# Reordering a slab load, a gate load and a memory normalisation in a one-core hybrid decoder step

**Trace summary.** One profiled execution on the slowest core, in us unless ns is written; L12 is line 12 of the kernel. 1 busy time (PEld: TensorE's weight loads), 2 busy tenths in 40 slices (PEclk: granted clock), 3 DMA queues, 4 the chain that ended last, 5 costly groups with the idle time before them and its releaser, 6 DMA issues.

```text
span 3392.6 us, 54577 instructions
## 1 busy us (share of the span) xinstructions
PE 3256.2 (96%) x21087; PEld 3135.5 (92%) x21087; DVE 1699.9 (50%) x2648; ACT 1016.4 (30%) x2224; POOL 981.1 (29%) x438
## 2 busy tenths in 40 slices
PE   8899999999999999999999899999899999999998
PEld 6899999999899999999999779999679999999998
DVE  5766566666310169888888834230343332223233
ACT  5344334444311135444454522121321101001010
POOL 3221222221122222222221102224334444444442
PEclk9999999999999999999999999999879999999999
DMA  4111011111222223333333473313231111111111
GB/s 138 46 52 45 23 46 44 50 44 40 87 75 87 87 57 108 96 88 107 93 92 110 137 240 125 118 44 106 106 118 39 55 41 47 48 46 47 47 47 66
DMA packets 342884, 262.25 MB, mean 77 GB/s; under 512 B 14108, under 2 KB 320997, under 8 KB 342693
## 3 DMA queue, kind: packets, MB, share of 16 engines
q1 hardware_dynamic: 326974, 241.00, 23.4%
q10 hardware_dynamic: 15792, 19.60, 1.6%
HBM read 214.15 MB, written 46.88 MB: 77 GB/s over the span
## 4 chain that ended last, share of the span: by engine, by line
PE 75%; DVE 15%; issue 4%; ACT 2%; DMA 2%; POOL 1%; DVEq 0%; SPq 0%; ACTq 0%; POOLq 0%; another core or an unknown queue 0%
PE psum L1540 9%; PE psum L1542 9%; PE psum L1541 9%; PE psum L1076 8%; PE psum L1078 8%; PE psum L1077 8%; PE psum L1210 4%; PE psum L1386 2%; PE psum L1388 2%; PE psum L1387 2%; PE psum L1346 1%; DVE arena L2312 1%; PE psum L1436 1%; PE psum L1201 1%; DVE arena L2800 1%
## 5 line engine op out<-in xcount | busy, mean ns | idle before, releaser
L1076 PE MATMUL psum<-xh,whe 128*128 128x344 f32 x2304 | 775.6, 337 | 0.5 <-issue 0.5
L1077 PE MATMUL psum<-xl,whe 128*128 128x344 f32 x2304 | 741.4, 322 | 0.0
L1078 PE MATMUL psum<-xh,wle 128*128 128x344 f32 x2304 | 740.9, 322 | 0.0
L3113 POOL TENSOR_TENSOR wle<-slab,whe 128x1024 fp32r<-128x1024 f32 x104 | 268.0, 2577 | 1353.7 <-ACT whe L1717 1353.7
L1076 PEld LDWEIGHTS psum<-xh,whe 128*128 128x128 f32 x2304 | 439.0, 191 | 3.1 <-issue 1.3
L1077 PEld LDWEIGHTS psum<-xl,whe 128*128 128x128 f32 x2304 | 439.4, 191 | 0.6
L1078 PEld LDWEIGHTS psum<-xh,wle 128*128 128x128 f32 x2304 | 437.4, 190 | 0.0
L3205 POOL TENSOR_SCALAR wparts<-slab 128x1024 fp32r<-128x1024 f32 x80 | 222.5, 2781 | 501.6 <-POOLq L68 501.6
L1540 PE MATMUL psum<-at,wparts 128*128 128x344 f32 x960 | 307.9, 321 | 5.2 <-DVE r L3022 5.2
L1542 PE MATMUL psum<-at,wparts 128*128 128x344 f32 x960 | 306.7, 319 | 0.0
L1541 PE MATMUL psum<-xlow,wparts 128*128 128x344 f32 x960 | 306.2, 319 | 0.0
(11 more groups left out here) (415 smaller groups left out, 6443.9 us busy)
## 6 DMA issues: line engine op xcount, KB each, us to landing
slab<-in_w_in_dram SPq DMA_DIRECT2D x96, 512.0 KB, 3.9
arena<-d_rows SPq DMA_DIRECT2D x40, 512.0 KB, 5.9
slab<-in_w_ff_up_dram SPq DMA_DIRECT2D x32, 512.0 KB, 3.8
slab<-in_w_ff_down_dram SPq DMA_DIRECT2D x32, 512.0 KB, 3.2
out_dram<-arena SPq DMA_DIRECT2D x24, 512.0 KB, 4.6
arena<-in_state_ssm_dram SPq DMA_DIRECT2D x16, 512.0 KB, 6.0
arena<-d_bc SPq DMA_DIRECT2D x16, 512.0 KB, 6.4
d_yb<-arena SPq DMA_DIRECT2D x16, 512.0 KB, 4.5
```

What stands on the lines that cost most here:

```text
L1076: pe.matmul(out, w_hi, a_hi, start=(k == 0), stop=False)
L1077: pe.matmul(out, w_hi, a_lo, start=False, stop=False)
L1078: mm = pe.matmul(out, w_lo, a_hi, start=False, stop=(k == KT - 1))
L3113: pool.tensor_tensor(rounded(wle[slot]), slab[slot][:, :], whe[slot], ALU.subtract).then_inc(wlo_ready, 1)
```

**Timings so far.**

- time, median of 3 runs: 3394.33 us (3389.44 to 3396.99)
- the profiled execution: 3394.33 us, span 3392.6 us
- PE busy: 3256.2 us (96%)
- DVE busy: 1699.9 us (50%)
- ACT busy: 1016.4 us (30%)
- POOL busy: 981.1 us (29%)
- DMA: 262.25 MB, mean 77 GB/s
- chain that ended last: PE 75%, DVE 15%, issue 4%, ACT 2%, DMA 2%, POOL 1%

**Task.**

```python
def mem_kv(mem, g_mem, w_mk, w_mv):
    m = rmsnorm(mem, g_mem)                      # mem (1, 256, 1024)
    k = (m @ w_mk).reshape(Bsz, N_MEM, X_HEADS, X_HEADDIM)
    v = (m @ w_mv).reshape(Bsz, N_MEM, X_HEADS, X_HEADDIM)
    return k, v

def block(x, mk, mv, ...):
    h = rmsnorm(x, g_mix)
    proj = h @ w_in                              # all input projections
    ...                                          # gated delta mixer -> o_a
    xbc, ssm_buf_new = causal_dwconv(xbc, ssm_buf, ssm_conv_w)
    xbc = jax.nn.silu(xbc + ssm_conv_b)
    y_b, ssm_S_new = ssd_chunked(...)            # 8 groups, 8 chunks of 128 tokens in the kernel
    y_b = rmsnorm(y_b * jax.nn.silu(z), ssm_norm_w)
    merged = jax.nn.sigmoid(gate_a) * (o_a @ w_gdn_up) + jax.nn.sigmoid(gate_b) * (y_b @ w_ssm_up)
    x = x + merged @ w_out
    x = x + cross_attn(rmsnorm(x, g_x), mk, mv, w_cq, w_co)
    hf = rmsnorm(x, g_ff) @ w_ff_up
    return x + jnp.square(jax.nn.relu(hf)) @ w_ff_down, ...
```

**Change tried.** Three orders are changed, and nothing is computed otherwise. In the last group, SyncE issues weight slab 3 of the keys behind `csb_load` in place of before it. In the loop of the up-projection, both slabs of a tile are issued before its gate tile. In the last group, ScalarE takes the tanh of the fourth convolved tile before the squares of the memory rows, and VectorE takes the reciprocal of the root after the `tx` multiplies and the sample products in place of before them.

```diff
--- before.py
+++ after.py
@@ -863,8 +863,6 @@
                 if not more:
                     kv_slab(2)
                 sample_rows_store(g)
-                if not more:
-                    kv_slab(3)
                 csb_load(g, 3)
                 if more:
                     ssm_slab(g + 1, 4)
@@ -897,7 +895,7 @@
                              ).then_inc(gateb_loaded[i], 16)
 
             sp.wait_ge(yb_stored, 64 * SG_N // 2)
-            for s in range(4, KV_N):
+            for s in range(3, KV_N):
                 if s == 6:
                     sample_rows_load(SG_N - 1, 0, b8_loaded)
                 if s == 10:
@@ -934,9 +932,9 @@
             with sp.Fori(1, KT // 2) as pair:
                 j = pair * 2
                 for i in range(2):
-                    upb_slab(j, i, 0)
                     gateb_load(j, i)
-                    upb_slab(j, i, 1)
+                    for u in range(2):
+                        upb_slab(j, i, u)
             w_out = io["w_out"][0].rearrange("(k p) c -> p k c", p=P)
             load_slab(W_OUT, 0, 0, w_out[:, :, 0:P])
             sp.dma_start(x1v, d_xT.rearrange("k p t -> p k t")).then_inc(x1_vtok_loaded, 16)
@@ -2032,9 +2030,6 @@
                                    ).then_inc(memsq_ready, 1)
                 act.wait_ge(memsq_ready, MT)
                 act.activation(mstat[:, :], mstat[:, :], ACT.Sqrt, scale=1.0 / D, bias=eps[:, :]).then_inc(mroot_ready, 1)
-
-            def memory_scaled():
-
                 act.wait_ge(mrn_ready, 1)
                 for t in range(MT):
                     act.activation(memtok[:, t, :], memtok[:, t, :], ACT.Copy, scale=mrn[:, t:t + 1]
@@ -2086,9 +2081,8 @@
                 if more:
                     high_weights((6 * g, W_SSM + 7))
                 else:
+                    stanh(g, 3)
                     memory_squares()
-                    stanh(g, 3)
-                    memory_scaled()
                     memory_rows()
                 act.wait_ge(shs_ready, g + 1)
                 decays(g, 0)
@@ -2695,9 +2689,6 @@
                 def by_pair(t, j):
                     return t[:, 512 * j:512 * (j + 1)].rearrange("p (c r e) -> p c r e", c=2, r=HPG)
 
-                if not more:
-                    dve.wait_ge(mroot_ready, 1)
-                    dve.reciprocal(mrn[:, :], mstat[:, :]).then_inc(mrn_ready, 1)
                 for j in range(4):
                     bk = got(G, f"tx{j}", g).rearrange("p (c r e) -> p c r e", c=2, r=HPG)
                     for t, dst in ((dt, xdt), (dtd, xdd)):
@@ -2710,6 +2701,9 @@
                     ins = dve.tensor_tensor(xdts[:, q * NB:(q + 1) * NB], sconv[1 + q][:, T:NT],
                                             shx[:, 17 * q:17 * q + NB], ALU.mult)
                 ins.then_inc(x_used, 1)
+                if not more:
+                    dve.wait_ge(mroot_ready, 1)
+                    dve.reciprocal(mrn[:, :], mstat[:, :]).then_inc(mrn_ready, 1)
                 dve.wait_ge(x_used, g + 1)
                 if not first:
                     mix(g, 3)
```

**After the run.** Slower: a run takes 0.66% more time than it did.

The changed kernel takes 3413.07 us, median of 5 runs (3410.2 to 3419.72), against 3390.4 us of the kernel before (median of 5, 3384.77 to 3396.99): a ratio of 1.0066, 95% interval 1.0048 to 1.0084, slower by 22.7 us.

A forecast was written before the change was run, and what follows sets the result against it. TensorE, 96% busy over the span, was taken as the bound; normalisation 5.0 + slab 3 5.2 + gate load 0 = 10.2 us, plus 1 us for the clock, gave 3405.5 us, range 3398.5 to 3411.5.

The forecast's parts named there:

- 1 us more for the clock: After slab 3's new 6 us gap, TensorE's clock may return to 0.50, adding up to 4 us; 1 us was taken.
- the gate load: Up-projection loop: read as going behind its tile's second slab and needed a whole output tile later; priced at 0.
- key slab 3: Last group: issued behind the 512 KB row load, TensorE waits some 6.0 us, less 0.8 us slab 4 cost: 5.2 us.
- The memory normalisation: Last group: last scaling starts near 1925.5, 5.0 us later; transposes and scores behind it move with it.
- The way to the other side: Not slower, 3397 us: slab 3 lands quickly; shorter table-load chain and scan's slack recover most of 5 us; within 0.2%: 0.21.

**Why the prediction was right about two waits and wrong about the third part.**

The outcome: the changed kernel is slower by 22.7 us (3413.07 against 3390.4 us, ratio 1.0066, interval 1.0048 to 1.0084). Forecast were 3405.5 us, a range of 3398.5 to 3411.5 and a sum of 10.2 us with 1 us more for the clock, on a kernel before of 3394.33 us. The direction was right; the measured slowdown is twice the forecast one, and the time lies above the range.

**The main cause of the measured time, and the step that failed: the gate load was priced at 0.** The change costs in three places: 9.1 us of the up-projection by the gate load's place, some 7 us of the last group by key slab 3, and some 3 us of it by the normalisation. The first is the largest, and it is the one that the forecast left out. The prediction said that the gate load goes behind its second slab and is needed a whole tile later. The change puts it ahead of both. That was an error in reading the diff: a removed line above the unchanged gate load, and a loop added below it. With the gate load ahead of both slabs and nothing else changed, the kernel takes 3399.26 us against 3390.94 (ratio 1.0025, 1.0014 to 1.0035), with one new wait of TensorE of 8.7 us on GpSimd's split of a slab; with the gate load behind both slabs, as the prediction took it, 3392.16 us (ratio 1.0004, 0.9993 to 1.0015) and no such wait. The whole change with only this order put back takes 3401.24 us, ratio 1.0044 (1.0027 to 1.0060) in place of 1.0066, and its up-projection is as long as before (148.5 us against 149.3).

How it costs: the gate load may be issued only when the first output tile is drained, because it overwrites that tile's gate buffer; the drain waits for a 4 MB load that lands 17 us after its issue. SyncE issues in order, so whatever stands behind the gate load waits with it. Before, the next weight slab was issued at 2052.26 and the gate load at 2061.14, which harmed nobody; after, the gate load goes at 2068.99 and the slab at 2069.70, and its landing (5.21 us), ScalarE's part (1.07) and GpSimd's part (4.04) stand between it and TensorE at 2080.16. With the first merged tile loaded by itself, so that the drain is not held, and the gate load still first, the wait is 1.1 us and the kernel takes 3389.71 us, ratio 1.0001 (0.9990 to 1.0011). The up-projection is 9.1 us longer in the changed kernel: 8.8 us of that wait and about 2 us for the first 16 or so matmuls behind it, 0.29 us apart in place of 0.16, less 1.6 us of small waits on VectorE that fell away there (2.6 to 1.0 us). The Trainium skill ("DMA: Bandwidth & Descriptors", section "🔬 Anatomy of one DMA — SWDGE (gpsimd) path") says that DMA engines never wait on semaphores and that any such wait is held on the issuing sequencer before dispatch; the trace agrees, by the slab issued 0.7 us behind the gate load that waited.

**The memory normalisation: start right, length too large.** Forecast was that TensorE's transposes of the scaled rows start 5.0 us later, since the squares go behind the tanh and the reciprocal behind 4.85 us of multiplies. They start 4.7 us later, counted from the load of the memory rows. But that the whole path behind them, transposes and scores, moves with them was too simple: with this part alone changed, the last group is only 2.9 us longer (96.9 against 94.0 us), and the kernel takes 3392.97 us, ratio 1.0004 (0.9994 to 1.0014). The 2.9 us are themselves uncertain by some 2 us, as the group took 91.7 to 95.3 us in five kernels that leave it alone. What was given back goes with the clock, which the prediction did not count here: TensorE's granted clock was at 0.50 in the gap, and it was back at 1.00 at 1928 in the changed kernel, 4.8 us after the transposes began at 1923.16; before, it averaged 0.67 between 1928 and 1930, over 7.4 us after they began at 1920.57. So less work fell to the low clock, and the score products behind the transposes took 2.35 us in place of 3.78. With the normalisation alone changed, TensorE was through slab 0 (when slab 2 is issued) only 2.0 us later than before, 27.7 against 25.7 us after the load of the memory rows. The clock also makes the short end of that spread: with only the gate load behind both slabs, an order that does not reach this group, it was back some 18 us after that load's issue in place of some 22 us, slab 2 was issued after 23.8 us, and the group took 91.7 us.

**Key slab 3: right in its wait, short in its clock.** Forecast was, for the slab issued behind the row load, a wait of some 6.0 us, less 0.8 us that slab 4 no longer costs. Measured were 5.9 us in the changed kernel and 6.1 us with this part alone, where the last group is 7.1 us longer (101.1 against 94.0). Against 5.2 us forecast, the rest is the clock: it fell to 0.50 in the gap, and the first 8 matmuls of slab 3 took 3.78 us, where the same 8 took 1.99 us in a run with the clock at 1.00. The prediction had named up to 4 us for this, which stood on no row, and taken 1; the 1.8 us on these 8 matmuls alone is more than that. In whole time this part alone measured less than the stage shows, 3394.69 us against 3390.94, ratio 1.0011 (1.0000 to 1.0022). The mechanism was as named: with slab 3 issued just as late after slab 2 (8.3 us, against 8.7), but ahead of the row load's 512 KB, the wait was 1.26 us, the clock stayed at 1.00, and the last group took 93.2 us. The Trainium skill ("DMA: Bandwidth & Descriptors", section "🔬 Queues, rings and completion order") says that on each DMA engine descriptors are consumed in ring order; these two runs agree, 7.7 us from issue to use behind the row load and 3.4 us ahead of it.

**The sum.** In the last group the two parts together made 10.1 us (104.1 against 94.0), where 10.2 us and 1 us for the clock were forecast: an overpriced normalisation and an underpriced clock behind slab 3 came out even, which is luck. What is missing is the gate order, 9.1 us. The stages sum to 19.2 us; the remaining 3.5 us up to the median of 22.7 are not settled. They are within the interval of the ratio (16 to 28 us), and 1.4 us of them stand in an output projection at a lower granted clock that no part of the diff touches. Nor is it settled why the three parts, each changed alone, make only 13.6 us of whole time by their ratios, against 22.4 us together, while their stages alone make 18.8 us against 19.2; the ratio of each part is uncertain by 3 to 4 us to either side, that of the full change by 6.

**The way to the other side** (slab 3 lands quickly beside the row load, and the scan's slack takes back most of the delay, 3397 us) did not come: the slab landed behind the row load. Some 2 us of the normalisation's delay were given back, with the clock as above, and that the scan's slack had a part in it is not shown.

**What to carry to other kernels.**

On an engine that issues loads in order, ask of each load not when it is needed but what its *own* wait is, and who stands behind it: a load whose buffer frees late belongs behind the loads that could go at once. Price both sides of each moved line from the order of issues that results, written out line by line from the diff. A late slab can cost TensorE more than its wait: here gaps of 5.9 and 8.8 us were each followed by some 4 us at a granted clock of 0.50, which cost some 2 us more each. And a delay ahead of a stretch that already runs at the low clock can cost less than its length, as the 4.7 us of the normalisation did.

**What the runs showed that was not expected.**

- The attention stage (from the store of the queries to the first slab of the MLP) lasted from 207.8 to 214.5 us in the profiles of kernels that do not differ there: 214.5 before, 208.2 with the full change, 207.8 with the normalisation alone. It makes single spans of two kernels unfit for a comparison of 10 us: the profiled span of the changed kernel is only 12.2 us longer, as its attention stage was 6.3 us shorter and everything ahead of the last group 2.1 us. Over the whole stage the granted clock averaged 0.84 in the kernel before and 0.88 in the changed one, and TensorE was busy for 193.2 and 186.0 us with the same work; its idle time was 21.3 and 22.1 us. So the difference goes with the clock; what set the clock was not tested.
- A slab pays for a large load that stands ahead of it. With the 4 MB load of the merged tiles issued ahead of the fourth slab of the up-projection (and the gate load ahead of both slabs), that 512 KB slab was in use only 9.9 us after its issue (2040.55 to 2050.43), where the slab issued right behind a gate load in the changed kernel landed in 5.21 us. TensorE's wait moved from GpSimd's split (8.7 us to 2.3) to VectorE's part of the activations (6.6 us), and the kernel took 3399.09 us, ratio 1.0031 (1.0019 to 1.0042): no gain over the gate order alone.
